# Three unrolled Python loops over 14 channel blocks become hardware loops in a one-core decoder layer

## The chip, the core and the metric

The kernel runs on one core of a Trainium2 chip. The metric is device time in microseconds (us) of one launch. TensorE is called PE here, and its weight loads PEld; VectorE is DVE, ScalarE is ACT, GpSimd is POOL, and SyncE, which issues all DMAs of this kernel, is SP. An engine's sequencer is the part that reads the engine's instructions, handles waits, registers and branches, and hands the rest on. TensorE's granted clock is given as a share of full speed: it is either 2.4 GHz (1.0) or 1.2 GHz (0.5) at any moment.

## What is computed

The reference is one layer of a hybrid decoder in float32 for 256 prompt tokens and 8 sequences of 4 sample tokens, with a model width of 2048. One input projection feeds two recurrent branches and four gates:

```
xn = _rmsnorm(x, norm_mix)
P = xn @ w_in
u, gate = P[..., 0:D_RNN], P[..., D_RNN:2*D_RNN]
uc, new_cbuf = _causal_conv(u, cbuf, conv_w, conv_b)
h, h_last = _rg_lru(uc, h0, first, ...)            # branch A, linear recurrence
br_a = (h * gelu(gate)) @ w_rg_o
z = prw + mu_shift * (prw_prev - prw)
o_b, S_last = _rwkv7(z, S0, ...)                   # branch B, matrix state 64x64 per head
br_b = o_b @ w_rw_o
x = x + (g_a * br_a + g_b * br_b) @ w_o
x = x + relu(_rmsnorm(x) @ w_up)**2 @ w_down
x = x + sigmoid(_rmsnorm(x) @ w_ple_gate) * (p @ w_ple)
```

## The kernel before, in words

The program is written by hand: each engine has one block with its own list of instructions, and semaphores tie the blocks together. Channels lie on the 128 partitions, in `KT = 16` blocks of 128 channels; tokens lie along the free axis (288 of them, 296 with the shifted rows).

**Units.** A projection of 128 output channels is a unit. SP loads its 128 columns of weights (1 MB) into `raw`, ACT copies them rounded to `wh`, DVE writes the rest `raw - wh` to `wl`, and PE does 48 matmuls (16 blocks of input channels, three products `wh*xh`, `wh*xl`, `wl*xh`, each with its own weight load) into one PSUM bank. Two slots of `raw`, `wh`, `wl` and two banks take turns. The semaphores are `raw_in`, `hi_done`, `lo_done` and `unit_done`.

**The mixing loop.** `step(it, units, chain)` exists once in each of the blocks of PE, ACT and DVE. It runs for `it = 0 .. 16`. Step `it` does six units of channel block `it` (keys, receptance, values, two for branch A, a gate); between their parts it places the small work of both recurrences, by two tables: `EARLY` has the first part for block `it`, and `LATE` the rest for block `it - 1`. A step has 48 slots of 6 matmuls each; each table says after which slot a stage stands, and the three engines go through the same tables, so the order of a step is fixed by hand:

```
def step(it, units, chain):
    for slot in range(SLOTS):
        u, q = divmod(slot, PARTS)
        if units == "loop":
            first = 0 if u < 3 else NB
            if q == 0:
                read, count = [(gelu_ready, it), (ga_ready, it), ...][u]
                unit_ready(U_LOOP + it * LOOP_UNITS + u, read, count)
        unit_part(u % 2, xh, xl, first, NX, q)
        if chain:
            for name in LATE.get(slot, []):
                stage(name, it - 1, units != "loop")
        if units == "loop":
            for name in EARLY.get(slot, []):
                early(name, it)
```

Steps 0, 1 and 16 differ from the rest (other waits, no `LATE` part, or units of another gate); steps 2 to 15 are alike, and before the change they are written out 14 times by a Python loop (L914 for PE, L1202 for ACT, L1679 for DVE).

**Counts.** A wait names a semaphore and a value, most often a count that grows with `it`, as `pe.wait_ge(yy_read[l - 1], it)`. With a Python number it is a constant. With a loop variable it is a register, and a value such as `6 * it + 7` is computed by register instructions first. Tiles that are indexed by the block (`par`, `der`, `rwo`, `rga`, `outf`) then have an address that is computed likewise. DVE keeps two such counts of its own work, `dve_rg` and `dve_ch`, with fixed steps per iteration (`STEPS`), and waits on them wherever one of its instructions reads what the one before wrote. On PE the helper `apart` makes a count, and adds a wait for `cst_in`, which is long fulfilled, where the count is not a Python number:

```
def apart(value):
    if not isinstance(value, int):
        value = pe.snap(value)
        pe.wait_ge(cst_in, 16)
    return value
```

**The chain inside a step.** Late in step `it` (slots 44 to 46) come the stages `fin`, `mean` and `var` of block `it - 1`: PE sums with the matrix `bd`, DVE subtracts the mean into `yc` (L1314), ACT squares it (L1137), PE sums again, DVE writes `sd` (L1317), ACT takes the root (L1140), DVE the reciprocal (L1622), and three more DVE operations give `rwo`. Then step `it + 1` begins: DVE copies parameters to `ptu` (L1648), and the stage `ar` copies `dtc` (L1516) and `ptc` (L1517) and builds `bv` and `ar`; ACT evicts the gate `gat` (L1155), needs `ptc` for its sigmoids (L1077, L1079), and splits weights. In the stage `pairwise` (slot 5) PE multiplies `ar` with `btl` and `ktl`, DVE masks the results into `both` and builds `inv`. In `invert1a` (slot 9) PE waits on `tn_ready0` for that. Then DVE evicts the keys (`sd`, `zk`), ACT squares them (L1060), loads a table and takes a sigmoid `sigw` (L1062), and PE waits on `sig_ready` in the stage `ad` (slot 10).

**The phases.** After the mixing loop come 13 phases of 16 units each (gates, output projections, MLP, embedding gate), which have hardware loops (`pe.Fori`, `act.Fori`, `dve.Fori`; L935, L1211, L1685) of two units per turn. SP has a hardware loop over the steps too, and so has POOL.

Of the kernel before, what the change touches and what calls it, by code (L numbers as in the profile page):

```python
# [29 lines left out]
KT = D // P  # L30
# [131 lines left out]
def program(nc, a):  # L162
    ctx = ExitStack()
    with ctx:
# [445 lines left out]
        def _(pe):  # L610
# [278 lines left out]
# [6 lines that stand above are left out]
                            read, count = [(gelu_ready, it), (ga_ready, it), (ex_ready, 3 * it + 1), (ex_ready, 3 * it + 2),  # L895
                                           (ex_ready, 3 * it + 3), (ue_ready, it + 1)][u]
                            if not chain and u < 2:
                                read, count = low_ex, 3 + u
                            unit_ready(U_LOOP + it * LOOP_UNITS + u, read, count)
                    else:  # L900
                        first = NB
                        if q == 0:
                            unit_ready(U_GB + u, *((gelu_ready, KT), (ga_ready, KT))[u] if u < 2 else (gb_ready, u - 1))
# [7 lines that stand above are left out]

            step(0, "loop", False)
            step(1, "loop", True)
            for it in range(2, KT):  # L914
                step(it, "loop", True)
            step(KT, "gb", True)

# [82 lines left out]
        def _(act):  # L1000
# [175 lines left out]
# [5 lines that stand above are left out]
                            if u:  # L1181
                                evict(u - 1, it)
                            elif chain:
                                evict(5, it - 1)
                        elif u:
                            gb_evict(u - 1)
                        else:
                            evict(5, it - 1)
                    if q in HI_AT:
                        n, half = ((U_LOOP + it * LOOP_UNITS + u + 1, (U_LOOP + u + 1) // 2 + it * (LOOP_UNITS // 2)) if units == "loop"  # L1190
                                   else (U_GB + u + 1, (U_GB + u + 1) // 2))
                        hi_half(n, (u + 1) % 2, half, HI_AT.index(q))
                    if chain:
                        for name in LATE.get(slot, []):
                            stage(name, it - 1)
# [3 lines that stand above are left out]

            step(0, "loop", False)  # L1200
            step(1, "loop", True)
            for it in range(2, KT):  # L1202
                step(it, "loop", True)
            step(KT, "gb", True)
            gb_evict(5)
# [98 lines left out]
        def _(dve):  # L1304
# [371 lines left out]

            step(0, "loop", False)
            step(1, "loop", True)
            for it in range(2, KT):  # L1679
                step(it, "loop", True)  # L1680
            step(KT, "gb", True)
            lo(U_GB + 7, 1)
# [175 lines left out]
```

## Time and profile before

| | |
|---|---|
| median of 3 runs | 2878.36 us |
| lowest, highest | 2867.10, 2887.44 us |
| the profiled execution, its own time | 2887.44 us |
| its span, first to last instruction | 2885.7 us |
| outside the span | 1.7 us |
| PE busy | 2740.7 us, 95% of the span |
| PEld busy | 2547.4 us, 88% |
| DVE, ACT, POOL busy | 1666.8, 1193.8, 126.1 us (58%, 41%, 4%) |
| mean granted clock of PE | 0.958 |
| HBM | 346.12 MB read, 14.59 MB written |

The span has the first 139 us of setup and steps 0 and 1, then 14 steps until 1432 us, one more step, and the phases from some 1520 us on. The profile shows times of matmuls and of the operations of DVE, ACT and POOL; register, branch and semaphore instructions are not counted as busy, and show as "issue" or, with a q behind the engine's name, as time of its sequencer in the chain of waits.

### The profile page before, as it was taken

What the parts mean: (1) busy time and instruction counts of PE and PEld (TensorE: products, weight loads), DVE (VectorE), ACT (ScalarE), POOL (GpSimd) and SP (SyncE); (2) the same over time, 40 slices, a digit from 0 to 9 for tenths busy, and PEclk for the clock granted to TensorE, in tenths of its full rate; (3) what the DMA queues carried; (4) which work ended last, traced back from release to release, by engine and by line L of the source; (5) the groups of instructions that cost most, each with busy time, mean ns of one, the idle gap of its engine ahead of it and who ended that gap; (6) DMA issues with size and microseconds to landing.
All of it is one profiled execution on the core that took longest, in us unless ns stands there. A gap on an engine that the chain in (4) does not pass through costs nothing.

```text
span 2885.7 us, 55703 instructions
## 1 busy us (share of the span) xinstructions
PE 2740.7 (95%) x22780; PEld 2547.4 (88%) x22780; DVE 1666.8 (58%) x2866; ACT 1193.8 (41%) x1680; POOL 126.1 (4%) x105
## 2 busy tenths in 40 slices
PE   5999999999999999999999999989999999999897
PEld 4888888788888888888889999989999999999896
DVE  5666776666776666776634555554444444445654
ACT  3544554443454444444424333344433533522333
POOL 0101111101111101111100000000000000000000
PEclk8999999998999999999999999999999999999999
DMA  5533333333333333333336676545555655565543
GB/s 153 147 89 85 82 87 89 87 89 85 82 87 89 87 89 84 82 88 88 87 90 184 184 216 180 163 126 163 168 164 160 169 165 160 164 170 161 153 133 105
DMA packets 699759, 363.06 MB, mean 126 GB/s; under 512 B 43905, under 2 KB 698531, under 8 KB 698659
## 3 DMA queue, kind: packets, MB, share of 16 engines
q1 hardware_dynamic: 699598, 360.74, 45.8%
q8 instruction: 122, 2.00, 0.3%
q14 instruction: 39, 0.32, 0.0%
HBM read 346.12 MB, written 14.59 MB: 125 GB/s over the span
## 4 chain that ended last, share of the span: by engine, by line
PE 81%; DVE 13%; ACT 3%; DMA 1%; issue 1%; SPq 0%; DVEq 0%; ACTq 0%
PE bank L612 80%; DVE inv L1311 2%; DVE wl L1634 2%; DVE sd L1311 1%; DVE sd L1622 1%; PE bank L640 1%; DVE nrm L1314 1%; DVE yc L1314 1%; ACT L1062 1%; DMA raw<-w_in 1%; DVE both L1311 1%; DVE zk L1314 1%; DVE xl L1311 1%; DVE ar L1314 0%; DVE sd L1317 0%
## 5 line engine op out<-in xcount | busy, mean ns | idle before, releaser
L612 PE MATMUL bank<-xh,wh 128*128 128x288 f32 (+1 forms) x3136 | 1026.3, 327 | 37.8 <-DVE xl L1311 30.6
L612 PE MATMUL bank<-xl,wh 128*128 128x288 f32 (+1 forms) x3136 | 951.0, 303 | 0.0
L612 PE MATMUL bank<-xh,wl 128*128 128x288 f32 (+1 forms) x3136 | 949.6, 303 | 0.0
L612 PEld LDWEIGHTS bank<-xh,wh 128*128 128x128 f32 x3136 | 610.2, 195 | 83.5 <-issue 35.5
L612 PEld LDWEIGHTS bank<-xl,wh 128*128 128x128 f32 x3136 | 613.3, 196 | 7.7
L612 PEld LDWEIGHTS bank<-xh,wl 128*128 128x128 f32 x3136 | 612.1, 195 | 0.0
L1308 DVE TENSOR_TENSOR wl<-raw,wh 128x2048 fp32r<-128x2048 f32 x206 | 472.1, 2292 | 215.3 <-ACT wh L1006 215.3
L1006 ACT ACTIVATE wh<-raw 128x2048 fp32r<-128x2048 f32 x206 | 393.1, 1908 | 430.3 <-PE bank L612 421.0
L612 PE MATMUL bank<-sbl,wh 128*128 128x288 f32 x1792 | 535.3, 299 | 0.0
L612 PE MATMUL bank<-sbh,wl 128*128 128x288 f32 x1792 | 532.9, 297 | 0.0
L612 PE MATMUL bank<-sbh,wh 128*128 128x288 f32 x1792 | 529.6, 296 | 1.5 <-DVE wl L1308 1.5
L612 PEld LDWEIGHTS bank<-sbh,wh 128*128 128x128 f32 x1792 | 338.4, 189 | 1.7 <-issue 1.7
L612 PEld LDWEIGHTS bank<-sbl,wh 128*128 128x128 f32 x1792 | 336.8, 188 | 0.0
L612 PEld LDWEIGHTS bank<-sbh,wl 128*128 128x128 f32 x1792 | 336.6, 188 | 0.0
L1634 DVE TENSOR_TENSOR wl<-raw,wh 128x1024 fp32r<-128x1024 f32 x204 | 241.8, 1220 | 5.7 <-ACT wh L1174 4.2
L1174 ACT ACTIVATE wh<-raw 128x1024 fp32r<-128x1024 f32 x204 | 212.5, 1051 | 67.2 <-PE bank L612 66.0
L1601 DVE COPY us<-bank 64x128 f32<-64x128 f32 x64 | 18.5, 288 | 235.9 <-PE bank L612 235.9
L1311 DVE TENSOR_TENSOR inv<-inv,bank 64x512 f32<-64x512 f32 (+1 forms) x160 | 100.9, 630 | 78.5 <-PE bank L612 68.1
L1311 DVE TENSOR_TENSOR rga<-rga,bank 128x288 f32 x80 | 36.4, 454 | 180.8 <-PE bank L612 180.8
L1311 DVE TENSOR_TENSOR sbl<-tmp,sbh 128x288 f32 x64 | 29.4, 459 | 155.2 <-ACT sbh L1269 155.2
L1265 ACT ACTIVATE tmp<-bank 128x288 f32<-128x288 f32 x64 | 26.3, 411 | 199.0 <-PE bank L612 199.0
L1802 POOL TENSOR_TENSOR both<-ab,cst 128x1280 f32<-128x1280 f32 x16 | 47.7, 2983 | 1253.3 <-ACT ab L1101 1253.3
(283 smaller groups left out, 2855.5 us busy)
## 6 DMA issues: line engine op xcount, KB each, us to landing
raw<-w_in SPq DMA_DIRECT2D x116, 1024.0 KB, 5.9
raw<-w_up SPq DMA_DIRECT2D x64, 1024.0 KB, 6.3
raw<-w_down SPq DMA_DIRECT2D x64, 1024.0 KB, 5.9
raw<-w_rg_o SPq DMA_DIRECT2D x16, 1024.0 KB, 6.0
raw<-w_rw_o SPq DMA_DIRECT2D x16, 1024.0 KB, 5.9
raw<-w_o SPq DMA_DIRECT2D x16, 1024.0 KB, 5.9
raw<-w_ple_gate SPq DMA_DIRECT2D x16, 1024.0 KB, 6.1
s<-state_rwkv SPq DMA_DIRECT2D x32, 128.0 KB, 3.8
```

What stands on the lines that cost most here:

```text
L612: return pe.matmul(out, lhsT, rhs, start=start, stop=stop, skip_group_check=True)
L640: return pe.transpose(out, in_, ident)
L1006: act.activation(wh[slot][:], raw[slot][:], ACT.Copy).then_inc(hi_done, 1)
L1062: act.activation(sigw[:], bank[7][:, 0:NT], ACT.Sigmoid, bias=ptu[:, W0:W0 + 1]).then_inc(sig_ready, 1)
L1174: act.activation(wh[slot][:, k, :], raw[slot][:, k, :], ACT.Copy).then_inc((half_done, hi_done)[part], 1)
L1265: act.activation(tmp[u][:], bank[u][:, 0:NT], ACT.Relu).then_inc(h_relu, 1)
L1308: dve.tensor_tensor(wl[slot][:], raw[slot][:], wh[slot][:].bitcast(F32), ALU.subtract).then_inc(lo_done, 1)
L1311: return dve.tensor_tensor(out, x, y, op)
L1314: return dve.scalar_tensor_tensor(out, x, s, y, op0, op1)
L1622: dve.reciprocal(sd[:], sd[:]).then_inc(ch.sem, ch.one())
L1634: ins = dve.tensor_tensor(wl[slot][:, k, :], raw[slot][:, k, :], wh[slot][:, k, :].bitcast(F32), ALU.subtract)
L1802: pool.tensor_tensor(am, ab[:].unsqueeze(1).to_broadcast([P, 5, 4, CHUNK]), masks.unsqueeze(2).to_broadcast([P, 5, 4, CHUNK]), ALU.mult).t ...
```

## The change

The three Python loops over steps 2 to 15 become hardware loops. The body is written once per engine, and `it` is a register. Steps 0, 1 and 16, the blocks of SP and POOL and everything else stay.

```diff
@@ PE
             step(0, "loop", False)
             step(1, "loop", True)
-            for it in range(2, KT):
+            with pe.Fori(2, KT) as it:
                 step(it, "loop", True)
             step(KT, "gb", True)
@@ ACT
-            for it in range(2, KT):
+            with act.Fori(2, KT) as it:
                 step(it, "loop", True)
@@ DVE
-            for it in range(2, KT):
+            with dve.Fori(2, KT) as it:
                 step(it, "loop", True)
```

In the program's lists of instructions, ISA stands for a register instruction of several operations at once, REGISTER_ALU for one of a single operation. The first place is on DVE, where one step ends and the next begins, before the change (`yc`, `rwo` are the end of block `it - 1`, `ptu`, `dtc`, `ptc` the parameters of the next):

```order
L1622 RECIPROCAL sd<-sd 128x288 [waits y_root]
L1314 SCALAR_TENSOR_TENSOR yc<-yc,ptc,sd 128x288 [waits dve_ch]
L1314 SCALAR_TENSOR_TENSOR yc<-yc,ptc,bv 128x288 [waits dve_ch]
L1311 TENSOR_TENSOR rwo<-yc,gout 128x288 [waits dve_ch]
L1648 COPY ptu<-par 128x58 [waits conv_ready,dve_rg]
L1516 COPY dtc<-der 128x2 [waits early_end,m_ready,rwo_ready]
L1517 COPY ptc<-par 128x58
L1314 SCALAR_TENSOR_TENSOR bv<-zr,ptc,kp 128x288 [waits ptc_ready]
```

After the change the end of the loop's body on DVE reads:

```order
L1625 REGISTER_ALU
L1314 SCALAR_TENSOR_TENSOR yc<-yc,ptc,bv 128x288 [waits dve_ch]
L1627 REGISTER_ALU
L1311 ISA [waits dve_ch]
L1311 TENSOR_TENSOR rwo<-yc,gout 128x288
L1679 REGISTER_ALU
L1679 COMPARE_AND_BRANCH
```

and its head, to which the branch goes back (to the row behind the unconditional branch):

```order
L1679 UNCONDITIONAL_BRANCH
L1679 ISA
L1648 ISA [waits conv_ready,dve_rg]
L1648 COPY ptu<-par 128x58
L1513 REGISTER_ALU
L1514 REGISTER_ALU [waits rwo_ready]
L1516 ISA [waits early_end,m_ready]
L1516 COPY dtc<-der 128x2
L1517 ISA
L1517 COPY ptc<-par 128x58
L1314 SCALAR_TENSOR_TENSOR bv<-zr,ptc,kp 128x288 [waits ptc_ready]
```

Nothing changed places; eight register or branch instructions now stand between `rwo` and `ptc`, one ahead of `rwo`, and some waits went from the copy to the register instruction ahead of it. The second place is on ACT, at the head of a step, before and after the change (`sd` is the root of the stage `var`, `gat` the gate's eviction):

```order
L1140 ACTIVATE sd<-sd 128x288 [waits var_ready]
L1155 ACT_TABLE_LOAD [waits ga_saved]
L1155 ACTIVATE gat<-bank 128x288 [waits unit_done]
```

```order
L1202 UNCONDITIONAL_BRANCH
L1202 ISA
L1154 REGISTER_ALU [waits unit_done]
L1155 ACT_TABLE_LOAD
L1155 ACTIVATE gat<-bank 128x288 [waits ga_saved]
L1171 ISA
L1172 ISA [waits raw_in]
L1174 ACTIVATE wh<-raw 128x1024 [waits unit_done]
```

The table load still stands there once a step, and the wait for `unit_done` now stands ahead of it.

## Rows read from the trace of the kernel before

**Rows 1.** The page: busy time of engines, and the chain that ended last.
```profile
PE 2740.7 (95%) x22780; PEld 2547.4 (88%) x22780; DVE 1666.8 (58%) x2866; ACT 1193.8 (41%) x1680; POOL 126.1 (4%) x105
...
PE 81%; DVE 13%; ACT 3%; DMA 1%; issue 1%; SPq 0%; DVEq 0%; ACTq 0%
```

**Rows 2.** Waits within 14 steps, 226.5 to 1432 us: total, times, longest.
```profile
PE bank L612 <- DVE inv L1311: 25.8, 14, 1.9
...
PE bank L612 <- ACT sigw L1062: 20.4, 14, 2.5
...
PE bank L612 <- ACT rs L1129: 5.1, 14, 0.4
...
PE bank L612 <- ACT ysq L1137: 3.3, 14, 0.2
```

**Rows 3.** Chain of waits, 1157 to 1182 us: start, us, what.
```profile
1161.08 1.96 DVE sd L1622
...
1164.18 0.04 DVE rwo L1311
1164.22 0.08 issue
1164.30 0.05 DVEq L1515
1164.35 0.21 issue
...
1177.83 1.19 DVE zk L1314
```

**Rows 4.** Timeline of PE, 1173 to 1185 us: start, us, what, idle before.
```profile
1175.67 0.68 PE L612 MATMUL bank<-inv,both 64*64 64x64 f32 x16 [1.85 <-DVE inv L1311]
...
1181.45 0.75 PE L612 MATMUL bank<-low,a2s 96*128 96x288 f32 x2 [0.99 <-ACT sigw L1062]
```

**Rows 5.** Timeline of DVE at the same step, columns as above.
```profile
1163.07 0.52 DVE L1314 SCALAR_TENSOR_TENSOR yc<-yc,ptc,sd 128x288 f32<-128x288 f32 x1
1163.63 0.52 DVE L1314 SCALAR_TENSOR_TENSOR yc<-yc,ptc,bv 128x288 f32<-128x288 f32 x1
1164.18 0.46 DVE L1311 TENSOR_TENSOR rwo<-yc,gout 128x288 f32<-128x288 f32 x1
...
1164.75 0.19 DVE L1517 COPY ptc<-par 128x58 f32<-128x58 f32 x1
```

**Rows 6.** Timeline of DVE in a phase with a hardware loop.
```profile
1706.49 0.46 DVE L1311 TENSOR_TENSOR tmp<-bank,nsq 128x288 f32<-128x288 f32 x1 [0.57 <-PE bank L612]
1707.09 0.46 DVE L1311 TENSOR_TENSOR rwo<-rwo,tmp 128x288 f32 x1
```

**Rows 7.** Busy time by step: start:end, us, engines, PEclk, DMA, GB/s.
```profile
139.30:226.50 87.20, 82.24 (x773) 71.54 (x773) 58.67 (x132) 39.39 (x69) 7.67 (x7) 0.94 0.33 86
312.00:397.60 85.60, 82.18 (x773) 70.96 (x773) 58.62 (x132) 39.29 (x69) 7.67 (x7) 0.94 0.34 87
...
654.40:744.50 90.10, 85.12 (x773) 74.00 (x773) 58.70 (x132) 39.29 (x69) 7.69 (x7) 0.91 0.32 83
744.50:831.40 86.90, 83.05 (x773) 72.28 (x773) 58.70 (x132) 39.40 (x69) 7.66 (x7) 0.92 0.33 86
...
1002.70:1089.90 87.20, 82.18 (x773) 71.47 (x773) 58.75 (x132) 39.36 (x69) 7.73 (x7) 0.94 0.33 86
```

**Rows 8.** The page: queues of instruction fetches (packets, MB), and one small DMA.
```profile
q8 instruction: 122, 2.00, 0.3%
q14 instruction: 39, 0.32, 0.0%
...
s<-state_rwkv SPq DMA_DIRECT2D x32, 128.0 KB, 3.8
```

**Rows 9.** DMA queues within one step, 1089 to 1175 us.
```profile
q8 instruction: 7, 0.11, 0.6%
```

**Rows 10.** DMA queues within a phase, 1590 to 1684 us, all of them.
```profile
q1 hardware_dynamic: 32818, 20.07, 75.1%
```

## The prediction

> **What bounds the kernel now.** I read first the page's line of busy times and its chain that ended last: PE is busy 95% of the span and carries 81% of the chain, but DVE has 13% and ACT 3% of it [rows 1]. So PE sets the time, except in places. Where these are, the waits of the stretch with the 14 unrolled steps say [rows 2]: once in each step PE waits up to 1.9 us for `inv` of DVE and once up to 2.5 us for `sigw` of ACT, together 25.8 + 20.4 = 46.2 us in 14 steps; the waits for `rs` (0.4) and `ysq` (0.2) are small. The timeline of PE shows the two: 1.85 us idle ahead of `inv,both` at 1175.67, and 0.99 us ahead of `low,a2s` at 1181.45 [rows 4].
>
> The chain of waits of the same stretch tells what PE waits for. It lies on DVE nearly without a hole from the reciprocal at 1161.08 to the end of `zk` at 1177.83 + 1.19 [rows 3], and PE's wait for `sigw` shows that it then lies on ACT [rows 2, 4]. PE's work in these 20 us is not on the chain: it arrives early and idles. The reader is to see two kinds of stretch in a step of 85.6 us [rows 7]: some 20 us in which a us more on DVE is a us more for the step, and some 60 us in which PE is the bound and DVE and ACT have time.
>
> One more thing stands in the chain: between the start of `rwo` and the start of `ptu` are rows of "issue" (0.08, 0.21) and "DVEq" (0.05) [rows 3]. So DVE's sequencer already counts there. `ptu` starts right behind them, at 1164.35 + 0.21 = 1164.56 [rows 3], 0.38 us after `rwo`, while `rwo` runs 0.46 [rows 5]: the sequencer works ahead under the running operation, and what fits under it costs nothing.
>
> **The change part by part.** The work of the engines (matmuls, copies, their order) stays. Three things are added per step: register instructions, a branch per engine, and waits that read a register.
>
> Price of one register instruction on the path. No row of before has one in the loop, but the phases have them. Two dependent operations of DVE with constants follow each other within 1163.63 - (1163.07 + 0.52) = 0.04 us [rows 5]. In a phase, `rwo` with an address that is computed and a wait on `tmp` follows `tmp` within 1707.09 - (1706.49 + 0.46) = 0.14 us [rows 6]. The difference, 0.10 us, is what one register instruction behind a wait costs. Ahead of a wait that is still open, or under an operation that runs longer, it costs nothing.
>
> *DVE, step to step.* A body is some 230 instructions on DVE and 100 on ACT. Ahead of `rwo` stands one register instruction that waits for the count of `yc`: the case just priced, +0.10. Between `rwo` and `ptc` stand eight (the counter, the branch, the head's, and five for counts and addresses). At 0.10 each they take 0.80 us; the three copies between them cost as before 1164.75 - 1164.56 = 0.19 us from `ptu` to `ptc` [rows 3, 5]. That is 0.99 us from the start of `rwo` to the start of `ptc`, against 1164.75 - 1164.18 = 0.57 now [rows 5]: +0.42. `bv`, `ar` and all that follows on DVE are later by that. Sum on the chain +0.52 us a step.
>
> *DVE, the rest of the chain.* Until `zk` stand nine more (ahead of the `wl` halves, the masks, `inv`, `sd` and `zk`). Each follows an operation of 0.4 us or more, does not wait for it, and is done under it: nothing, except ahead of `sd`, where a register instruction with a wait replaces a plain wait; I take half a price, +0.05. With `ptc` late, ACT's sigmoids start later, but by no more than DVE does, and its next results are wanted later too.
>
> *ACT.* The branch, its counter and the first two register instructions stand under the root `sd`. The table load ahead of `gat` now follows the wait for `unit_done`, which is fulfilled by then. Nothing.
>
> *PE.* Its stages now have one more wait each (`cst_in`), so the wait that matters moves to an instruction of the sequencer, which can't run ahead over it. Where PE arrives late that is free. Where it arrives first and waits, the start comes some 0.1 us later: at `inv,both`, which is inside the idle stretch before `sigw` and costs nothing, and once at `rs` (wait of 0.4, [rows 2]), +0.10. PE's branch comes at the end of a step, when its queue of matmuls is filled, and 13 us later PE idles 1.85 us anyway [rows 4]: nothing.
>
> Sum: 0.52 + 0.05 + 0.10 = 0.67 us a step, times 14 = 9.4 us. The profiled execution of 2887.44 us would become 2896.8; it is the slowest of the three, 9.1 us over the median, and the sum on the median is 2878.36 + 9.4 = 2888 us.
>
> Bounds: 0 if all of it is hidden. At most, if each of the 22 register and branch instructions that DVE has between the reciprocal and `zk` costs its 0.10: 2.2 us a step, 31 us. I take 9.4, nearer the lower end, since the operations around most of them are longer than the instruction. A gain could only come from what straight code costs now, the fetching of instructions: 122 blocks on one queue [rows 8], 7 of them in one step [rows 9]. No wait of PE or DVE in the steps is put down to it, and 0.3% of the DMA engines' time [rows 8] is no load, so I take 0.
>
> **The rivals.**
>
> *All hidden.* The three copies wait for nothing if the sequencer is ahead. Against it: the "issue" and "DVEq" rows show that it isn't ahead there. 2878 us.
>
> *The jump back misses.* This is the mechanism for the other side. The body of PE is long: with a fetch of 16 KB (2.00 MB over 122) and 6 to 7 of them in a step [rows 8, 9], about 100 KB. If so much can't be kept, the jump to its head waits for a block. The nearest row for a small transfer from memory is 3.8 us from issue to landing [rows 8]. PE has 1.85 us to spare before `inv` [rows 4], so 1.95 us a jump remain, times 13 jumps = 25 us, with the sum above 35 us: 2913 us. It decides from 1.5 us per jump beyond what PE has to spare (19.5 + 9.4 = 29 us, 1%). For it: no row of before shows a jump as far. Against it: within a phase PE jumps back every two units, over a code of 96 matmuls and 96 weight loads, and the queues of 94 us of a phase have no packet of an instruction queue at all [rows 10], though such a body lies across a block's border more often than not. So at least the block before stays. DVE's and ACT's bodies are short.
> The Trainium skill (Runtime: NRT & Kernel Launch, Instruction fetch mechanics) says that prefetch is sequential, and that a taken branch to a target outside the present two pages has to fetch it by DMA before it goes on. By that rule this rival would be the forecast. The phases neither bear it out nor contradict it for a jump over six blocks.
>
> *The clock falls at a worse place.* Most steps take 85.6 us at a granted clock of 0.94; four of 87.2, 90.1, 86.9 and 87.2 stand out, the two slowest-clocked (0.91, 0.92) among them [rows 7]. A stretch at 1.2 GHz costs nothing while PE would wait for DVE, and something where PE is the bound. Steps that are 0.67 us longer meet it elsewhere. If each step were like the first row, 1.6 us more: 14 times 1.6 = 22, with the sum 32 us; for a third of them more than now, 17 us: 2895 us. The same could go the other way: without these four (1.6 + 4.5 + 1.3 + 1.6, some 9 us) the loop would cost nothing, 2879 us.
>
> **How the numbers follow.** Forecast as worked out (2888 us): 0.55. All hidden: 0.12. Clock, mostly worse: 0.15 (of this 0.04 over 1%, and 0.02 with over 1% gained). The jump misses: 0.16, nearly all over 1%. Something faster that I don't see: 0.02. A measurement of this kernel can tell about 1% (29 us) from no change. Within 1% are the forecast, the hidden case and most of the clock's: 0.78. Slower by over 1%: 0.18. Faster: 0.04. The range: downward the hidden case with the spread of the runs, 2868; upward the missing jump with its price, 2914.
>
> **What would show each step right or wrong.** In the profile after: `rwo` to `ptc` on DVE should be 0.9 to 1.1 us apart, not 0.57; `yc` to `rwo` 0.14; PE's idle time before `inv,both` should be about 2.4 us instead of 1.85, a step some 86.3 us, and the busy times per step unchanged. The chain must still go over DVE from the reciprocal to `zk`. If the body stays resident, the 7 packets of a step vanish and the page has about 122 - 13 x 6.2 = 41 packets in that queue; if it has over 100, the jump fetches, and PE should show an idle stretch at the head of each step. Wrong would be the forecast if PE idles at places where it was the bound (waits for `yy`, `us`, `m_ready`), since then register waits cost on the 60 us that I count as free, or if a step's DVE chain grows by 2 us.

## The result, and the profile after

The change makes the kernel slower: 3007.52 us median (3002.14 to 3012.02, 4 runs) against 2882.90 us (2867.10 to 2887.62, 4 runs) of the kernel before on the same chip. The ratio is 1.0432, 95% interval 1.0387 to 1.0477: some 125 us, where I had forecast 9.

The page of the kernel after, the lines that answer to [rows 1, 8]: busy times, queues of instruction fetches, and the chain that ended last.

```profile
span 2998.1 us, 57750 instructions
PE 2774.0 (93%) x22780; PEld 2572.5 (86%) x22780; DVE 1676.5 (56%) x2866; ACT 1197.0 (40%) x1680; POOL 125.8 (4%) x105
q8 instruction: 160, 2.62, 0.4%
q14 instruction: 17, 0.14, 0.0%
PE 82%; DVE 7%; issue 6%; ACT 2%; DMA 2%; SPq 0%; DVEq 0%; ACTq 0%
```

Two things are to be seen. "issue" has 6% of the chain, where it had 1%. And queue 8 brings 160 blocks of code, not the 122 of straight code, though the code is now only a third as long. The prediction had named 41 packets as the sign of a body that stays, and over 100 as that of a jump that fetches.

The waits of the kernel after, 226.5 to 1550 us (total, times, longest), beside [rows 2]:

```profile
PE bank L612 <- issue: 78.2, 26, 4.6
DVE rgi L1311 <- ACT rgi L1079: 76.2, 13, 6.1
DVE bv L1311 <- PE bank L612: 27.8, 13, 2.6
PE bank L612 <- DVE inv L1311: 26.2, 14, 1.9
PE bank L612 <- ACT sigw L1062: 20.9, 14, 2.5
PE bank L612 <- ACT rs L1129: 6.4, 14, 0.5
```

A new kind of wait stands on PE: 26 times, two for each of the 13 jumps back, 78.2 us. The old waits on `inv`, `sigw` and `rs` grew by 0.4, 0.5 and 1.3 us in all. Of the profiled executions' difference, 2998.1 - 2885.7 = 112.4 us of span, these idle times are 78.2, and the growth of PE's busy time, 2774.0 - 2740.7 = 33.3, is nearly all that is left. (Two single executions stand here, so it is 112 us and not the 125 of the medians.) The second part is the clock. Busy time by step after, as in [rows 7]:

```profile
292.30:386.40 94.10, 84.84 (x775) 73.24 (x775) 59.40 (x131) 39.52 (x69) 7.67 (x6) 0.91 0.31 80
386.40:482.60 96.20, 86.37 (x775) 74.64 (x775) 59.49 (x131) 39.66 (x69) 7.67 (x6) 0.88 0.30 78
482.60:577.40 94.80, 84.78 (x775) 73.13 (x775) 59.38 (x131) 39.52 (x69) 7.64 (x6) 0.91 0.31 79
```

Steps of 94 to 96 us instead of 85.6, at a mean clock of 0.88 to 0.91 instead of 0.94, with the same matmuls and 2.7 to 4.2 us more busy time for them.

Where PE stands, the timeline of PE after shows at the first jump (only rows with idle time ahead):

```profile
299.92 0.59 PE L612 MATMUL bank<-xh,wh 128*128 128x296 f32 x1 [4.31 <-issue]
302.65 0.62 PE L612 MATMUL bank<-xl,wh 128*128 128x296 f32 x1 [1.40 <-issue]
```

The timeline of PE's weight loads at the same place:

```profile
295.19 0.19 PEld L612 LDWEIGHTS bank<-xh,wl 128*128 128x128 f32 x1
299.89 0.29 PEld L612 LDWEIGHTS bank<-xh,wh 128*128 128x128 f32 x1 [4.51 <-issue]
300.06 0.33 PEld L612 LDWEIGHTS bank<-xl,wh 128*128 128x128 f32 x1
```

PE stops 4.31 us at the head of the loop, does four matmuls, and stops again for 1.40. Behind the stop the same weight load takes 0.33 us instead of 0.19. The granted clock of that stretch, 0.50 in the third column from the end (columns as in [rows 7]), says why:

```profile
299.90:303.30 3.40, 1.98 (x6) 1.63 (x7) 2.01 (x12) 0.00 (x0) 0.00 (x0) 0.50 0.02 5
```

The clock fell to its lower level (1.2 GHz), and this is where the added busy time comes from.

DVE's timeline at the same jump answers to [rows 5]:

```profile
298.37 0.52 DVE L1314 SCALAR_TENSOR_TENSOR yc<-yc,ptc,bv 128x288 f32<-128x288 f32 x1
299.04 0.46 DVE L1311 TENSOR_TENSOR rwo<-yc,gout 128x288 f32 x1
299.76 0.19 DVE L1648 COPY ptu<-par 128x58 f32 x1 [0.27 <-issue]
...
300.26 0.19 DVE L1517 COPY ptc<-par 128x58 f32 x1
...
307.67 0.46 DVE L1311 TENSOR_TENSOR rgi<-rgi,xc 128x288 f32<-128x288 f32 x1 [5.55 <-ACT rgi L1079]
309.92 0.46 DVE L1311 TENSOR_TENSOR bv<-bank,zv 128x288 f32<-128x288 f32 x1 [1.79 <-PE bank L612]
```

The register instructions are there: `yc` to `rwo` takes 299.04 - (298.37 + 0.52) = 0.15 us (forecast 0.14), `rwo` to `ptc` 1.22 us (forecast 0.99, at most 1.1, so more than was said). But here they lie in time that DVE would have waited anyway, for a little later DVE waits 5.55 us for a sigmoid of ACT that waits for PE, and 1.79 for PE itself. PE's late start is handed on to DVE, and comes back to PE: the wait for `inv` is still 1.9 us.

### The profile page after: what moved, and what is told of

The parts are those of the page before. It is cut to its first block, busy times and chain, and to the rows that moved or that the text cites. A ratio compares the mean times of both kernels' runs of the same rounds, so it can differ in the third digit from the quotient of the medians.

```text
span 2998.1 us, 57750 instructions
## 1 busy us (share of the span) xinstructions
PE 2774.0 (93%) x22780; PEld 2572.5 (86%) x22780; DVE 1676.5 (56%) x2866; ACT 1197.0 (40%) x1680; POOL 125.8 (4%) x105
## 4 chain that ended last, share of the span: by engine, by line
PE 82%; DVE 7%; issue 6%; ACT 2%; DMA 2%; SPq 0%; DVEq 0%; ACTq 0%
PE bank L612 81%; PE bank L640 2%; DVE wl L1634 1%; DVE nrm L1314 1%; DVE sd L1311 1%; DVE inv L1311 1%; ACT L1062 1%; DVE zk L1314 1%; DMA raw<-w_in 1%; DVE xl L1311 1%; DVE both L1311 0%; DVE wl L1308 0%; DVE yc L1314 0%; DVE sums L1336 0%; DMA nsq<-gb_scratch 0%
```

## The experiments

The question was first which engine's loop it is, then whether the price is per jump or per step, then how much code PE keeps. In the diffs below `pad(n)` stands for

```
for k in range(n):
    pe.wait_ge(cst_in, 16)
    pe.wait_ge(xs_in, 16 * 5)
```

n instructions of PE that wait for semaphores fulfilled long ago, and only move the code behind them. PE's 31,300 instructions came in 122 blocks before, so a block is 256 instructions (16 KB), and the loop's body, counted in the program's list, 1603, that is 6.26 blocks. Where a block's border lies was read from the kernel after: the second stall, some 10 instructions behind the loop's head.

### e1 and e2: which engine

e1, against the kernel after:

```diff
@@ ACT
-            with act.Fori(2, KT) as it:
+            for it in range(2, KT):
@@ DVE
-            with dve.Fori(2, KT) as it:
+            for it in range(2, KT):
```

e2, against the kernel after:

```diff
@@ PE
-            with pe.Fori(2, KT) as it:
+            for it in range(2, KT):
```

> PE alone has the hardware loop; ACT and DVE are written out as before. Theory F (the jump back waits for its code): the whole loss is PE's, 13 jumps times some 9.3 us, about 3000 to 3008 us; the page shows 160 packets of queue 8, and PE waits some 4.4 and 1.5 us for 'issue' at each step's head. Rival R (register instructions on the chain of DVE, as I forecast, only dearer): with DVE written out the loss is gone, 2880 to 2890 us.

> ACT and DVE have their hardware loops, PE is written out as before. Theory F: no jump over many blocks is left; only my forecast's terms on DVE remain, 14 times 0.52 us, so 2883 to 2892 us, with 122 packets of queue 8. Rival R: nearly the whole loss stays, about 3000 us.

e1: 3005.88 us, ratio 1.0452 (1.0430 to 1.0474), 160 packets of queue 8. e2: 2887.35 us against 2876.44, ratio 1.0031 (1.0012 to 1.0050), 122 packets. PE's loop alone gives the whole loss, and writing out the other two wins nothing of it back. Rival R fell. e2 gives what the loops of ACT and DVE cost by themselves, 9 us (3 to 14). How it arises, two timeline rows of DVE show, the reciprocals of two steps that follow each other, of the kernel before:

```profile
383.28 1.95 DVE L1622 RECIPROCAL sd<-sd 128x288 f32<-128x288 f32 x1 [0.51 <-ACT sd L1140]
468.84 1.95 DVE L1622 RECIPROCAL sd<-sd 128x288 f32<-128x288 f32 x1 [0.51 <-ACT sd L1140]
```

The same two rows of e2:

```profile
734.82 1.95 DVE L1622 RECIPROCAL sd<-sd 128x288 f32<-128x288 f32 x1 [0.51 <-ACT sd L1140]
820.79 1.95 DVE L1622 RECIPROCAL sd<-sd 128x288 f32<-128x288 f32 x1 [0.51 <-ACT sd L1140]
```

85.56 us a step became 85.97, in the steps that nothing disturbs: 0.41 us, where the forecast had 0.52 + 0.05 for DVE. Fourteen of these are 5.7 us. From the first to the last of the loop's 14 reciprocals e2's profiled execution takes 1131.8 us, that of before 1120.1: 11.7 more. Thirteen times 0.41 are 5.3 of it; the rest lies in five longer steps (87.5 to 90.5 us), where before has three (86.9 to 90.1). In two of the five the mean granted clock is 0.91, in the other three 0.94 as elsewhere, so the clock explains them only in part.

How the 0.41 comes about shows on DVE. Between [rows 5] and the `zk` of [rows 3] the kernel before has

```profile
1171.60 2.69 DVE L1311 TENSOR_TENSOR inv<-ab,cst 128x256 f32<-128x256 f32 x1
```

and e2, behind its reciprocal at 734.82,

```profile
739.20 0.19 DVE L1517 COPY ptc<-par 128x58 f32 x1
746.05 2.35 DVE L1311 TENSOR_TENSOR inv<-ab,cst 128x256 f32<-128x256 f32 x1
751.93 1.18 DVE L1314 SCALAR_TENSOR_TENSOR zk<-sd,ptu,ex 128x288 f32<-128x288 f32 x1
```

`ptc` starts 739.20 - 734.82 = 4.38 us behind the reciprocal, against 1164.75 - 1161.08 = 3.67 before: 0.71 us later. But `inv<-ab` takes 2.35 us instead of 2.69, and `zk` starts 17.11 us behind the reciprocal, against 16.75: only 0.36 are left. Why `inv<-ab` is shorter was not tried. On PE the lateness stands ahead of `bv`, in a wait of the weight loads that the kernel before doesn't have:

```profile
PEld bank L612 <- DVE bv L1314: 7.8, 13, 0.6
```

### e3: per jump or per step

```diff
-            with pe.Fori(2, KT) as it:
-                step(it, "loop", True)
+            with pe.Fori(1, KT // 2) as i2:
+                step(2 * i2, "loop", True)
+                step(2 * i2 + 1, "loop", True)
```

> As the change, but PE's loop has two steps per turn (7 turns, 6 jumps back instead of 13). Theory F: cost goes by the jump, 6/13 of it stays, 2883 + 57 = 2940 us (2935 to 2948). Rival: cost by the step, because of registers, waits and added instructions in the body: 3005 us as after.

2937.55 us against 2876.44, ratio 1.0215 (1.0194 to 1.0235): 61 us for 6 jumps, with 12 idle stretches of PE for "issue", two per jump. The price is per jump.

### e4: the head of the loop moved by 16 instructions

```diff
+            pad(16)
             with pe.Fori(2, KT) as it:
```

> As the change, but 16 harmless waits stand ahead of PE's loop, so that its head comes a few instructions behind the start of a 16 KB block instead of some 10 ahead of its end. Theory F with its second part (the short second stall is the next block, wanted at once): the stall of 1.3 to 2.1 us behind the first few matmuls goes, the first of 4.4 stays; 13 times 1.4 to 2.1 us less, and a little clock, 2980 to 2990 us. Rival: the second stall is part of starting again after a long stop, wherever the block ends: it stays, 3007 us.

2884.47 us, ratio 1.0040 (1.0025 to 1.0055). Both expectations were wrong: not the second stall alone is gone, but nearly the whole loss. The page of e4:

```profile
PE 2725.9 (95%) x22780; PEld 2531.3 (88%) x22780; DVE 1668.3 (58%) x2866; ACT 1193.9 (41%) x1680; POOL 126.1 (4%) x105
q8 instruction: 43, 0.70, 0.1%
```

43 packets: each block of the shorter program once, and none twice. So my picture that a jump over six blocks always fetches fell too. Sixteen instructions decide between no refetch and refetching everything. What they change in the count of blocks: the body with its 6.26 blocks began 10 instructions ahead of a border and touched 8 blocks; begun 6 behind one, it touches 7. Theory C was made of this: PE keeps 8 blocks of 16 KB, and the block behind the body's last, which is fetched ahead, needs room too. 8 + 1 don't fit, 7 + 1 do. Blocks that are used in a circle push each other out, each just before it is wanted, so that one block too many means that all nine are fetched in each step: 43 + 13 * 9 = 160, the number on the page of the kernel after. Its DMA queues in one step, 386.4 to 482.6 us, say the same, where [rows 9] had 7:

```profile
q8 instruction: 9, 0.15, 0.6%
```

### e5 and e6: count of blocks, or place of the head

In both the waits stand where PE waits for the first units, ahead of the mixing loop, not at the loop: 175 in e5, 215 in e6, half of them at each place.

```diff
+            pad(175 // 2)          # e6: 215 // 2
             pe.wait_ge(xt_dve, 4)
...
+            pad(175 - 175 // 2)
             for n in range(4):
                 unit_ready(n, low_ex if n > 1 else None, n - 1)
```

> As the change, with 175 harmless waits ahead of PE's work on the first units (where PE waits anyway), so that the loop's head comes some 165 instructions behind a block's start and its end some 20 ahead of another's: the body touches 7 blocks. Theory C (PE keeps 8 blocks of 16 KB: those of the body and the one fetched ahead must fit): 7 + 1 fit, no block is fetched twice, about 43 packets of queue 8, 2883 to 2892 us. Rival H (only a head at a block's start is harmless, since the two short runs of the last experiment differ in that alone): the stalls are back, 2985 to 3008 us and about 160 packets.

> The same with 215 waits, 40 instructions on: head some 205 behind a block's start, and the body's end some 15 instructions into an eighth block. Theory C: 8 + 1 don't fit, and as blocks are used in a circle every one is fetched again in every step: about 160 packets, a stall of 4.2 to 4.6 us at each jump; the next block is wanted only 50 instructions later, so the second stall is under 1 us; 2975 to 3000 us. Rival H2 (what hurts is a head within the last dozen instructions of a block): as e5, 2883 to 2892 us.

e5: 2881.43 us against 2881.67, ratio 1.0003 (0.9981 to 1.0025), 43 packets. A head in the middle of a block is as good as one at its start. Rival H fell.

e6: 2909.99 us, ratio 1.0114 (1.0073 to 1.0154), its runs wide apart (2896.89 to 2928.78). Neither expectation held. The queue of PE's instructions on the page of e6:

```profile
q8 instruction: 62, 1.02, 0.1%
```

The waits within its steps:

```profile
PE bank L612 <- issue: 9.0, 2, 5.1
```

19 packets more than e5, and 2 idle stretches instead of 13, so theory C as I had written it fell here: in most turns nothing is fetched. The queue says when something is. From 300 to 462 us it has no packet, then, from 462 to 474 us (PE's stop is from 472.5 to 477.6), and from 474 to 560 us:

```profile
q8 instruction: 1, 0.02, 0.5%
...
q8 instruction: 8, 0.13, 0.6%
```

The other stop, 3.94 us ahead of 913.37, has one packet from 902 to 908 us and eight from 908 to 1000 us, and all other turns between 300 and 1410 us have none. So 8 blocks of body do stay, by themselves; they are lost in the turns in which a ninth is fetched ahead of the jump, and then all nine are fetched. In the kernel after PE has some 56 instructions to go in the eighth block when it enters it, in e6 some 15, and the ninth is asked for in two turns only. That it depends on how long PE stays in the block fits the two; what exactly starts the fetch ahead was not tried.

### e7: the same miss at another place

```diff
-            with pe.Fori(2, KT) as it:
-                step(it, "loop", True)
+            step(2, "loop", True, <slots 0 to 9 up to invert1a>)
+            with pe.Fori(2, KT - 1) as it:
+                step(it, "loop", True, <invert1a to slot 47>)
+                step(it + 1, "loop", True, <slots 0 to 9 up to invert1a>)
+            step(KT - 1, "loop", True, <invert1a to slot 47>)
```

> PE's loop begins and ends in the middle of a step, just ahead of the stage invert1a, where PE idles 1.9 us in every kernel so far (12 jumps back; 13 turns, the parts left over are written out). By count its head is some 10 instructions ahead of a block's end, so by theory C it misses as the change does. Theory S (the 1.9 us in front of inv are spare there, but not at the old place, since DVE's work on that path itself waits for PE's first slots): a jump costs 4.4 - 1.9 + 1.5 and some clock, 4 to 6 us, times 12, 2930 to 2950 us. Rival (PE's idle time is no cover anywhere, a miss costs 9.3 us wherever it is): 2990 to 3000 us.

2932.95 us against 2881.67, ratio 1.0172 (1.0138 to 1.0206): 51 us for 12 jumps, 4.3 us each instead of 124.6 / 13 = 9.6. The waits within the steps of e7:

```profile
PE bank L612 <- issue: 79.8, 24, 4.2
...
PE bank L612 <- DVE inv L1318: 5.8, 12, 1.8
...
PE bank L612 <- ACT sigw L1069: 3.5, 2, 2.5
```

Its chain of waits at the first jump (start, us, what):

```profile
311.66 0.43 DVE inv L1318
312.09 2.39 issue
314.48 0.44 PE bank L612 x3
314.92 2.87 issue
317.79 2.26 PE bank L612 x15
```

PE idles as long at the jump as in the kernel after (79.8 us in 24), but two other waits shrink. The one for `inv`, 26.2 us there, is down to 5.8: the stall lies in it, and only 2.39 us of the first one are left on the chain behind `inv`. The one for `sigw`, 20.9 us there, is down to 3.5, for DVE and ACT go on while PE stands. Together they take up 37.8 of the 79.8 us. So the place is worth half the price, and the idle time ahead of `inv` and `sigw` is cover only for a stall that stands right ahead of it.

### e8: PE's loop alone, resident

e1 with `pad(16)`, placed as in e5.

> PE's hardware loop alone, with 16 harmless waits ahead (head at a block's start, as e4), ACT and DVE written out. By theory C nothing is fetched twice (43 packets); what stays is what I forecast for PE's waits on registers, 0.1 us a step: 0 to +3 us on before, 2876 to 2880 us. Rival (a jump or register waits cost PE more, and it is they that make the 8 to 11 us of e4): 2884 to 2889 us.

2880.93 us against 2881.67, ratio 0.9990 (0.9973 to 1.0008), 43 packets. PE's register instructions, its 13 jumps and the added waits for `cst_in` cost nothing that can be measured (0.1 us a step was forecast). A loop on PE with a third of the code is as fast as straight code, and not faster: no version here beats the kernel before.

### e9: a long body with the head at a border

e3 with `pad(16)` ahead of the loop.

> As e3 (PE's loop with two steps per turn, 6 jumps back, a body of some 12.5 blocks), with the 16 harmless waits of e4 ahead, so that the head stands at a block's start. Theory C (8 blocks of 16 KB are kept): the body can't fit wherever its head is; 6 stalls of 4.2 to 4.6 us stay, about 140 packets of queue 8, and only the second stall (1.5 to 1.8 us) goes: 10 to 12 us less than e3, 2922 to 2932 us. Rival H (the head's place in its block decides, not the length): no stall, 2883 to 2890 us.

2922.71 us, ratio 1.0168 (1.0135 to 1.0200), 133 packets. A body of 12.5 blocks misses wherever its head is, and the 6 second stalls are gone (27.9 us in 6 idle stretches, where e3 had 35.6 in 12). The gain on e3, 15 us, is somewhat more than the 10 to 12 I had expected. The packets bear out the count of blocks: this body touches 14 blocks in e3 and 13 in e9, and one more is fetched ahead, so 6 jumps bring 6 * 15 = 90 and 6 * 14 = 84. Each block once would be some 49 (43, and 6 for the second step), which makes 139, as e3's page has, and 133.

### e10 and e11: longer bodies on DVE and ACT

PE is written out; two steps per turn on ACT and DVE in e10 (as in e3's diff), seven in e11. One run and one profile each.

> PE written out; ACT's and DVE's loops have two steps per turn. DVE's body is some 460 instructions, 3.6 of the blocks of 128 (8 KB) that queue 14 brings. If these engines keep several blocks too: no packet of queue 14 more than the few of e2 for the longer code (17 to 22), no idle stretch of DVE for 'issue' over 0.4 us at its jumps. Rival (two blocks are kept): 40 packets or more, and DVE stands 3 to 5 us at each of 6 jumps, in front of ptu.

> PE written out; ACT's and DVE's loops have seven steps per turn, one jump back. DVE's body is some 1620 instructions, 12.6 blocks of 8 KB. If DVE keeps 8 blocks as PE does: its one jump misses, DVE stands 2 to 5 us for 'issue' ahead of ptu once, near 811 us of the span, and that step is longer by 2 to 5 us; ACT's body (some 740 instructions, 5.8 blocks) fits. Rival (DVE keeps more, or its stall is hidden): no idle stretch over 0.5 us there.

e10 took 2911.99 us, 34 more than before's median beside it, and has 50 packets of queue 14, not 17. Two rows of the waits within its steps:

```profile
DVE ptu L1649 <- issue: 16.9, 6, 3.0
PE bank L612 <- DVE bv L1315: 16.4, 6, 2.9
```

DVE's timeline at the first jump of e10:

```profile
386.08 0.46 DVE L1312 TENSOR_TENSOR rwo<-yc,gout 128x288 f32 x1
389.29 0.19 DVE L1649 COPY ptu<-par 128x58 f32 x1 [2.76 <-issue]
```

This was the rival, with a stop a little shorter than its 3 to 5 us: DVE keeps less code than PE. A body of 1.8 blocks of 8 KB stays (e2 has no such stretch), one of 3.6 doesn't. At each of 6 jumps DVE stands 2.8 us in front of `ptu`. The reciprocals stand at 382.87, 474.50 and 560.20 us: 91.63 us for the step with the jump, 85.70 for the one without, so a stall of 2.8 us costs 5.9. PE waits for DVE's `bv` in its turn (2.65 us at the first jump), and the mean granted clock of the 5.86 us behind that wait is 0.71; how the rest adds up, one profile doesn't settle. e11 has the same stall once, 2.82 us ahead of `ptu` at 824.31, as expected, and 2881.48 us. What I had not expected is a stall of ACT as well, among the waits of e11's steps:

```profile
ACT L1155 <- issue: 3.5, 1, 3.5
```

ACT's body of 730 instructions (5.7 blocks of 8 KB), which should have fitted if ACT kept 8 of its blocks, was fetched again too, and e10's of 210 was not.

## Why the prediction was wrong

**What sets the time now.** Right for the kernel before: a chain over DVE from the reciprocal to `zk`, and PE elsewhere; e7 shows it by the waits that a stall of PE fits into. That PE's work in these 20 us is off the chain holds only while PE is early: when it came late, DVE's `rgi` and `bv` waited for it.

**The register instructions.** Near in the sum, partly by luck. Forecast were 0.57 us a step on DVE and 0.10 on PE, 9.4 us in all. On DVE it measured 0.41 (e2), but not by the forecast's terms: up to `ptc` 0.71 us were added and not 0.52, and a shorter `inv<-ab`, which the forecast didn't have, gave 0.34 back. PE's idle time ahead of `inv` did not grow to 2.4 us either (longest 1.9 in e2 and e4). On PE nothing can be measured (e8). The three loops without a miss take 7 to 16 us more than before in e4 (1.0025 to 1.0055) and from 5 less to 7 more in e5 (0.9981 to 1.0025). Had the body stayed, the result would have been well inside the range: 2884.47 and 2881.43 us, where the forecast was 2888.

**The jump back.** This is the step that failed. I gave the miss a chance of 0.16 and a time of 2913 us, and bounded the range by it. It happened in every jump. As evidence against it I took phases whose body spans two blocks; that said nothing on a body of eight, as the text itself noted, and I still let it weigh. Half of the count that decides was at hand: 6.26 blocks touch 7 or 8, by where they begin. That PE keeps 8, and that one more is fetched ahead, only the experiments showed.

**Its price.** Also wrong, by nearly five times: 1.95 us a jump against 9.6. Three terms were off. The stop is 4.0 to 4.6 us, where I had taken 3.8, and a second of 1.3 or more follows, since the head stood 10 instructions ahead of the next block's border: together 78.2 / 13 = 6.0 us a jump. The 1.85 us ahead of `inv` covered nothing, since DVE's chain has a branch that starts with PE's first slots (`rgi` and `bv` wait for them), and so comes late with PE; e7 shows that the cover is real where the stall stands behind that branch. And each stop costs clock, 33.3 us more of busy time over the run, or 2.6 us a jump, a term that I had only for small shifts of the steps. 6.0 + 2.6 = 8.6 us is what the two profiled executions differ by (112.4 / 13); the medians have 9.6.

The Trainium skill (Runtime: NRT & Kernel Launch, Instruction fetch mechanics) says that a taken branch to a page outside the present window of two has to fetch that page by DMA before execution goes on. That the jump waits for a fetch, the trace of the kernel after shows (4.31 us idle, 9 packets a step). The window of two is not what PE shows: in e4 and e5 it jumps back over a body that touches seven blocks of 16 KB and fetches none. The same section of the Trainium skill gives PE 128 KiB of instruction memory and most engines 32 KiB; eight blocks of 16 KB are those 128, so the runs agree with this figure for PE, which the prediction didn't use.

**Clock.** Steps that meet the clock's dips elsewhere: small in the sum, as forecast. Single steps vary more than before (83.0 to 90.6 us in e4, 85.5 to 90.1 before, from reciprocal to reciprocal), but e4, e5 and e8 lie within 0.4% of before.

## What to carry to other kernels

Before a long straight program becomes a loop, count the body's instructions in blocks of the fetch queue (packets and bytes of the page give the block), add one for where it begins and one that is fetched ahead, and compare that with what the engine was seen to keep; packets of the instruction queue per turn then tell at once whether the body stays. If it misses by a few instructions, moving the code behind a few idle ones gives nearly all of it back (e4, e5); a shorter body should do the same, which was not tried. If a miss can't be avoided, put the jump right ahead of a place where the engine waits for another anyway, and behind the work on which that other depends (e7).

## What the runs showed of the hardware

- PE's code comes in blocks of 16 KB, 256 instructions. A body that touches 7 blocks stayed (e4, e5, e8: 43 packets); one of 8 stayed over 11 of 13 jumps, and was lost at the two ahead of which a ninth was fetched (e6: 62 packets); 8 with a ninth, or 12.5, were fetched anew in every turn (160, 133 packets). That fits room for 8 blocks that replace each other in order.
- DVE kept a body of 231 instructions (1.8 blocks of 8 KB) and not one of 456 (3.6). Where between them its limit lies was not measured. ACT kept 210 instructions (e10) and not 730 (e11), which rests on one profile each.
- A missed jump stopped PE for 3.8 to 5.1 us (e7, after, e6) and DVE for 2.8 to 3.0 (e10, e11). Where the head stood some 10 instructions ahead of a border, a second stop followed (1.40 us at the first jump of after, 2.87 in e7); in e9, with the head at a block's start, none did.
- After a stop of 4.3 us the granted clock was at its lower level (0.50): the same weight load took 0.33 us instead of 0.19.
